# Reordering the work of all engines from the rotary stage to the up projection, with zero matmuls in two gaps and an earlier clear of a query buffer

### What is the reference?

```python
h = rmsnorm(x, norm_mix_pre)
q, k, v, u = split(h @ w_in)                       # 8 heads x 64, and u: 4 groups x 128
q, k = rope(q), rope(k)
y_attn = moba_attention(q, k, v)                   # own block (causal) + top-3 past blocks by q . mean(k)
y_pool = (trailing_means(u) - u) @ w_pool + b_pool # per group; then times pool_scale
x = x + rmsnorm(concat(y_attn, y_pool) @ w_out, norm_mix_post)
h = rmsnorm(x, norm_ffn_pre)
gate, val = split(causal_conv3(h @ w_up) + conv_b)
out = x + rmsnorm((silu(gate) * val) @ w_down, norm_ffn_post)
```

### Which lines change?

The lists of TensorE, ScalarE, VectorE and GpSimd are replaced from the early projections to the first up-projection units; most edits swap neighbours or split a group of `p`, `P`, `Q`, `U` or `O` matmuls and interleave its parts with others. The matmuls of the layer stay the same in number and shape. Zero matmuls are 10 ahead of `T2` (2 before) and 24 behind it (none before). `zq1` stands behind `rs3` instead of `rs7`, and waits for the fourth root instead of the eighth. As `ks` may now come ahead of the `km` that reads the same buffer, it waits for it.

```diff
-        W62@0 T0@1 W15@0 T1@2 W2@0 V0:0-4@3 W1@0 V0:4-6 W6@0 V1:0-2@4 V0:6 V1:2-5 V0:7 V1:5-8 W2@0 T2@0 V0:8-11 V1:8-11
+        W62@0 T0@1 W15@0 T1@2 W2@0 V0:0-4@3 W1@0 V0:4-6 W6@0 V1:0-2@4 V0:6 V1:2-5 V0:7 V1:5-8 W10@7 T2@0 W24@7 V0:8-11 V1:8-11
...
-        p69 V13:5-8 U5:6-8 s73@2 gT2 p70 s74@0 U6:0@4 p71 s75@1 U6:1-5 s76@2 s77@0 s78@1 U6:5-8 U7:0@5 s79@2 U7:1 s80@0
-        U7:2 s81@1 U7:3-5 s82@2 U7:5-8 P1.0:0-6@6 P1.1:0-6@7 P1.2:0-6@4 V14@5 P1.0:6-8 P1.1:6-8 P1.2:6-8 P1.3:0-7@5
...
+        p68:1-4 p69:0-3 s72@1 p69:3 V13:5-8 U5:7 s73@2 gT2:0 p70:0 gT2:1-3 p70:1-4 s74@0 U6:0@4 s75@1 U6:1 gT2:3 p71
+        U6:2-5 s76@2 s77@0 s78@1 U6:5-8 U7:0@5 s79@2 U7:1 s80@0 U7:2 s81@1 U7:3-8 P1.0:0@6 s82@2 P1.0:1-3 P1.1:0@7
+        P1.0:3 P1.1:1-3 P1.0:4-6 P1.1:3-5 P1.2:0-3@4 P1.1:5 P1.2:3-6 V14@5 P1.2:6 P1.0:6-8 P1.1:6-8 P1.2:7 P1.3:0-7@5
...
     "dve": """
-        r0.3 ks0.0 r1.0 km0.0 ks0.1 r1.1 km0.1 ca4.1 ca4.3 ca4.4 ca4.6 r1.2 r1.3 r2.0 ca5.1 ca5.3 ca5.5 ca5.7 r2.1 r2.2
+        r0.3 ks0.0 r1.0 km0.0 ks0.1 r1.1 ca4.4 km0.1 r1.2 ca4.1 ca4.6 ca4.3 ca5.7 ca5.1 ca5.5 r1.3 ca5.3 r2.0 r2.1 r2.2
...
     "pool": """
-        mh rv0 rs0 rv1 rs1 rv2 rs2 rv3 rs3 rv4 rs4 rv5 rs5 rv6 rs6 rv7 rs7 zq1 pb wp ib0 ib1 st0.0 st0.1 mv0.0 mv0.1 st1.0
+        mh rv0 rs0 rv1 rs1 rv2 rs2 rv3 rs3 zq1 rv4 rs4 rv5 rs5 rv6 rs6 rv7 rs7 pb wp ib0 ib1 st0.0 st0.1 mv0.0 mv0.1
...
                 elif name == "zq":
                     for c in range(8):
                         pool.wait_ge(*cast[(1, c)])
-                    pool.wait_ge(*rooted[NP - 1])
+                    pool.wait_ge(*rooted[3])
                     pool.memset(MEM[64:72, aQT + 2048:aQT + 4096], 0.0).then_inc(zeros_set[1].sem, 1)
...
                     dve.wait_ge(*staged[(u, s)])
+                    if u > 0:
+                        dve.wait_ge(*key_sums[(u - 2, s)])
                     dve.tensor_reduce(out=ksum[:, s, :], in_=stg[u % 3][s].rearrange("p (j n) -> p j n", j=2), axis=AX.X,
```

More of the change, by code:

```diff
@@ new lines @@
+        Q2.0:0@3 V7:7 Q2.0:1-8 Q2.1@0 Q3.0:0@4 Q3.1:0@7 Q3.0:1-4 fold6.1:0@2 Q3.1:1-4 Q3.0:4-8 Q3.1:4-8 Q4.0:0-4@6
+        Q4.1:0@5 fold6.0:0-2@1 fold6.2:0@3 fold6.0:2-4 fold6.1:1 Q4.0:4-6 fold6.1:2 Q4.0:6-8 fold6.2:1-4 fold6.1:3
+        fold6.3@0 Q4.1:1-8 Q5.0@4 Q5.1:0-2@7 fold7.0:0-2@1 fold7.1:0@2 fold7.2:0@3 fold7.0:2 fold7.1:1 fold7.0:3
+        fold7.1:2 Q5.1:2-4 fold7.2:1 Q5.1:4 fold7.2:2-4 fold7.3@0 fold7.1:3 Q5.1:5-7 U0:0-4@6 Q5.1:7 s0@1 U0:4-10 s1@2
+        U0:10-13 s2@0 U0:13-15 U1:0-2@3 U0:15 s3@1 U1:2-5 s4@2 s5@0 U1:5-14 s6@1 U1:14-16 U2:0-3@5 s7@2 U2:3-5 s8@0 s9@1
@@ new lines @@
+        U2:5-7 p0:0@3 U2:7 p0:1-4 p1:1-3 U2:8 p1:3 p2:2 U2:9 p2:3 s10@2 U2:10-12 p3 U2:12-16 U3:0-6@6 p4:0@3 U3:6-10
+        p4:1-4 s11@0 s12@1 U3:10-12 p5 p6:2 U3:12 p6:3 p7 U3:13-16 Q6.0:0@4 s13@2 s14@0 Q6.0:1-3 p8:0@3 s15@1 p8:1-4
+        p9:1-3 Q6.0:3 p9:3 Q6.0:4 s16@2 p10 s17@0 Q6.0:5-7 s18@1 p11 Q6.0:7 s19@2 Q6.1:0-3@7 s20@0 s21@1 Q6.1:3 s22@2
+        Q6.1:4-6 p12@3 p13 p14 p15 Q6.1:6-8 V8:0-7@5 p16@3 p17 p18 s23@0 p19 V8:7 s24@1 V9:0-5@6 s25@2 V9:5 s26@0 V9:6
+        s27@1 V9:7 Q7.0:0-2@4 p20@3 p21 p22:2 Q7.0:2 p22:3 Q7.0:3-5 s28@2 Q7.0:5 p23 s29@0 s30@1 Q7.0:6-8 Q7.1:0-2@7
@@ new lines @@
+        s31@2 Q7.1:2 p24@3 s32@0 p25 p26 s33@1 Q7.1:3 s34@2 p27 Q7.1:4-7 s35@0 Q7.1:7 s36@1 s37@2 p28@3 P0.0:0@5 P0.0:2
+        p29:1-3 P0.2:0@4 p29:3 p30 p31 s38@0 P0.0:3-8 P0.1:0@6 P0.1:2-7 P0.2:2-5 P0.1:7 P0.2:5-8 s39@1 s40@2 P0.3:0@7
+        P0.3:2-6 p32@3 p33 p34 p35 p36 s41@0 p37 p38:0-3 V10:0@5 p38:3 V10:1-4 p39 s42@1 s43@2 V10:4-6 s44@0 Q8.0@6
+        Q8.1@4 p40@3 p41 p42 p43 p44:0-3 Q9.0:0-5@6 s45@1 Q9.0:5-7 Q9.1:0@4 Q9.0:7 Q9.1:1-5 s46@2 Q9.1:5-7 p44:3 p45:0-3
+        Q9.1:7 s47@0 P0.3:6 s48@1 V10:6-8 p45:3 P0.3:7 p46:0 s49@2 p46:1-4 Q10.0@6 Q10.1@5 s50@0 Q11.0:0-7@7 Q11.1:0@4
@@ new lines @@
+        s91@2 U9:0-4@6 s92@0 s93@1 s94@2 U9:4-8 s95@0 Q15.0:0@4 Q15.1:0-4@7 Q15.0:1-8 Q15.1:4-7 gate3:0@5 p88:0-2@3
+        gate3:1 p88:2-4 p89 p90 p91 Q15.1:7 p92 p93 p94 s96@1 p95 s97@2 s98@0 U10:0-4@6 s99@1 U10:4 s100@2 U10:5 U11:0@4
+        U10:6 s101@0 s102@1 U10:7 U11:1-3 gate3:2 s103@2 U11:3 gate3:3-12 p96:0@3 gate3:12-16 p96:1-4 s104@0 p97 s105@1
+        p98 p99 U11:4 p100:0-2 s106@2 p100:2-4 p101 p102 p103 s107@0 p104:0 s108@1 p104:1-4 p105 U11:5 s109@2 U11:6
+        s110@0 U11:7 p106 P2.0:0-2@7 p107 P2.0:2 P2.1:0-2@6 s111@1 P2.0:3 P2.1:2 s112@2 P2.1:3-5 P2.0:4 P2.1:5 s113@0
@@ new lines @@
+        P2.2:0-2@4 P2.1:6-8 P2.2:2 P2.0:5 s114@1 P2.0:6-8 P2.2:3 p108:0@3 P2.2:4-7 p108:1-3 s115@2 p108:3 p109 p110
+        P2.2:7 p111 s116@0 p112:0-2 P2.3:0-2@7 p112:2-4 s117@1 p113 p114 p115:0-2 s118@2 p115:2-4 P2.3:2 s119@0 gT3 p116
+        P2.3:3-5 s120@1 p117 P2.3:5-8 s121@2 p118 V15:0-2@6 s122@0 p119:0-3 O0:0@4 p119:3 O0:1-7 p120:0-3@3 s123@1
+        s124@2 p120:3 p121 s125@0 p122:2 V15:2-4 s126@1 V15:4 s127@2 p122:3 V15:5 s128@0 V15:6 p123 p124 p125 p126:0-2
+        s129@1 U12:0@7 p126:2-4 p127:0-2 s130@2 V15:7 p127:2-4 p128 s131@0 p129 U12:1 s132@1 p130:0-3 s133@2 U12:2
@@ new lines @@
+        p130:3 U12:3 p131:0-3 s134@0 O0:7 p131:3 U12:4 O0:8 U12:5 O0:9-14 p132:0@3 O0:14-16 p132:1-4 p133 U12:6 U13:0@6
+        p134:2 s135@1 s136@2 s137@0 U13:1-4 s138@1 p134:3 U13:4-6 U12:7 s139@2 s140@0 U13:6-8 p135 p136 p137 p138:0-2
+        s141@1 p138:2-4 U14:0@7 s142@2 p139 p140:0-3 U14:1 p140:3 s143@0 s144@1 p141 U14:2 s145@2 p142 O1:0-2@4 p143
+        O1:2-15 p144:0-2@3 O1:15 p144:2 s146@0 p144:3 p145 s147@1 s148@2 U14:3-6 U15:0@6 U14:6-8 s149@0 s150@1 U15:1-4
+        s151@2 U15:4-7 p146 s152@0 s153@1 U15:7 P3.0:0-3@7 p147 s154@2 p148 p149 p150 p151:0-3 s155@0 p151:3 p152 s156@1
@@ new lines @@
+        p153:0-2 O2:0@4 p153:2-4 O2:1-3 p154:0 P3.0:3-5 p154:1-4 s157@2 O2:3 s158@0 p155 O2:4-6 s159@1 O2:6-8 s160@2
+        O2:8 p156:0@3 s161@0 s162@1 p156:1-4 O2:9-11 p157 p158 s163@2 O2:11 p159 s164@0 p160 p161:0-3 s165@1 p161:3 p162
+        O2:12-14 s166@2 p163:0-2 P3.0:5 s167@0 p163:2-4 p164 O2:14-16 p165:0-2 P3.0:6 s168@1 P3.1:0@6 p165:2 P3.0:7
+        P3.1:1 s169@2 p165:3 p166 P3.1:2-6 p167:0 P3.1:6 p167:1-4 P3.2:0-4@7 s170@0 P3.1:7 P3.2:4-8 s171@1 s172@2 P3.3@6
+        p168:0@3 s173@0 p168:1-4 s174@1 p169:1-3 s175@2 p169:3 p170:2 s176@0 O3:0@6 p170:3 O3:1 s177@1 O3:2 p171 p172
@@ new lines @@
+        p173 p174 p175 p176 s178@2 s179@0 s180@1 p177 O3:3-6 p178:0-3 s181@2 p178:3 O3:6-8 s182@0 p179:0-3 s183@1
+        O3:8-11 s184@2 s185@0 s186@1 O3:11 p179:3 O3:12-15 s187@2 O3:15 O4:0@4 p180@3 p181 p182 p183 p184 p185 p186:0-3
+        s188@0 p186:3 s189@1 p187 s190@2 O4:1-5 s191@0 p188 O4:5-7 p189 s192@1 p190 s193@2 s194@0 p191:0-3 O4:7 p191:3
+        O4:8-11 s195@1 O4:11 s196@2 O4:12 s197@0 s198@1 O4:13 p192@3 p193 O4:14 s199@2 p194 O4:15 s200@0 O5:0-2@6 s201@1
+        p195 O5:2 s202@2 O5:3-5 p196:0 O5:5 p196:1-4 p197:0-3 O5:6-8 p197:3 p198 p199 p200 s203@0 p201 s204@1 s205@2
@@ new lines @@
+        p202:0-3 O5:8-10 p202:3 p203:0 O5:10 s206@0 p203:1-4 O5:11 p204 s207@1 p205:0-2 s208@2 p205:2-4 O5:12-14 s209@0
+        p206 O5:14-16 s210@1 p207 O6:0@4 s211@2 O6:1-4 s212@0 O6:4-6 s213@1 O6:6 s214@2 p208@3 s215@0 p209 O6:7-9 p210
+        s216@1 p211 p212 p213 O6:9 s217@2 p214 p215:0 s218@0 p215:1-4 O6:10-12 p216 s219@1 s220@2 p217 s221@0 p218:0-3
+        O6:12 p218:3 O6:13 s222@1 p219:0-3 O6:14 p219:3 s223@2 p220:0-2 O6:15 p220:2-4 s224@0 p221:0 O7:0@6 p221:1-3
+        s225@1 p221:3 p222 O7:1-3 p223 s226@2 s227@0 O7:3 s228@1 O7:4-6 s229@2 O7:6-10 p224@3 s230@0 s231@1 p225
@@ new lines @@
+        s257@1 s258@2 p255:0 O10:0@4 p255:1-4 O10:1-5 s259@0 O10:5-8 s260@1 Y1@3 s261@2 s262@0 O10:8-12 s263@1 p256@3
+        p257 p258 p259 p260 p261 O10:12 p262 s264@2 s265@0 p263 s266@1 O10:13-16 O11:0@6 s267@2 p264 p265 s268@0 O11:1
+        s269@1 p266 O11:2-7 s270@2 p267 O11:7 s271@0 p268:0-2 O11:8 s272@1 p268:2-4 p269:0-2 O11:9 p269:2-4 s273@2 p270
+        O11:10 s274@0 p271 O11:11-13 s275@1 O11:13 s276@2 O11:14 s277@0 O11:15 s278@1 p272@3 F0:0@4 s279@2 p273 s280@0
+        p274 p275 F0:1 p276 p277 F0:2 p278 s281@1 p279:0-3 F0:3-7 p279:3 s282@2 F0:7 p280:0-2 s283@0 p280:2-4 s284@1
@@ new lines @@
+        p281 F0:8 p282 s285@2 F0:9-11 p283:0 s286@0 p283:1-3 F0:11 p283:3 s287@1 p284 s288@2 p285 F0:12 s289@0 p286
+        F0:13-15 p287 s290@1 F0:15 s291@2 F1:0-2@6 s292@0 F1:2 Y2:0@3 F1:3-5 s293@1 F1:5-8 s294@2 Y2:1-3 s295@0 F1:8
+        Y2:3 s296@1 F1:9-12 p288@3 p289 p290 p291 p292 p293 s297@2 p294 F1:12 p295 s298@0 F1:13 s299@1 p296 s300@2 p297
+        F1:14 p298:0 F1:15 p298:1-4 s301@0 s302@1 p299:0-2 F2:0@4 p299:2-4 s303@2 p300 F2:1-6 s304@0 p301 F2:6-8 s305@1
+        p302 F2:8 p303 s306@2 F2:9 s307@0 F2:10-12 s308@1 F2:12 s309@2 s310@0 F2:13-15 p304@3 p305 F2:15 s311@1 p306:2
@@ new lines @@
+        F3:0-2@6 p306:3 F3:2-4 p307 p308 s312@2 p309 p310 s313@0 F3:4-6 p311 s314@1 F3:6 s315@2 p312 p313:0 s316@0
+        p313:1-4 F3:7 p314:0-2 F3:8 p314:2-4 s317@1 s318@2 p315 F3:9 s319@0 p316 F3:10-12 p317:0 F3:12 p317:1-4 F3:13-15
```

(54 more changed lines are left out.)

170 lines of the change are left out of this document (38 added, 132 removed).

### What does the profiler show before the change?

One profiled execution on the slowest core, in us unless ns is written; L12 is line 12 of the kernel. 1 busy time (PEld: TensorE's weight loads), 2 busy tenths in 40 slices (PEclk: granted clock), 3 DMA queues, 4 the chain that ended last, 5 costly groups with the idle time before them and its releaser, 6 DMA issues.

```text
span 767.8 us, 15600 instructions; the slowest of 8 cores (766.4 to 767.8 us)
## 1 busy us (share of the span) xinstructions
PE 749.0 (98%) x4738; PEld 377.1 (49%) x4738; DVE 464.4 (60%) x695; ACT 386.0 (50%) x619; POOL 333.9 (43%) x438
## 2 busy tenths in 40 slices
PE   7899999999999999999999999999999999999996
PEld 6546545555555555444444444444444444444443
DVE  3787685662545665688887770422777777772223
ACT  4648647367789899544545440211545544441112
POOL 1367653442567872567755461100344344321000
PEclk9899999999999999999999999999999999999999
...
GB/s 249 326 263 178 107 204 182 57 93 69 130 153 223 162 197 125 110 152 163 165 196 130 112 124 86 96 179 109 111 83 80 67 74 84 0 1 55 110 82 83
DMA packets 63072, 99.25 MB, mean 129 GB/s; under 512 B 35856, under 2 KB 41872, under 8 KB 61968
## 3 DMA queue, kind: packets, MB, share of 16 engines
...
...
HBM read 100.60 MB, written 16.78 MB: 153 GB/s over the span
## 4 chain that ended last, share of the span: by engine, by line
PE 91%; issue 2%; DMA 2%; POOL 1%; DVE 1%; ACT 1%; SPq 0%; DVEq 0%; ACTq 0%; POOLq 0%
PE ps L1350 39%; PE ps L1364 20%; PE ps L1301 7%; PE ps L1234 7%; PE ps L1222 6%; PE ps L1336 6%; PE ps L1314 4%; DMA MEM<-w_vu 2%; POOL MEM L673 1%; PE ps L1282 0%; ACT MEM L892 0%; SPq L530 0%; POOL MEM L667 0%; DVE MEM L974 0%; POOL MEM L730 0%
## 5 line engine op out<-in xcount | busy, mean ns | idle before, releaser
L1350 PE MATMUL ps<-MEM 128*128 128x512 bf16 x1408 | 310.4, 379 | 0.4 <-issue 0.4
L945 DVE SCALAR_TENSOR_TENSOR MEM<-ps,MEM 128x1023 f32<-128x1023 f32 (+1 forms) x176 | 225.0, 1281 | 76.1 <-ACT MEM L918 68.3
L673 POOL TENSOR_TENSOR MEM<-MEM 128x1024 bf16<-128x1024 f32 (+4 forms) x97 | 192.7, 1993 | 148.8 <-DVE MEM L1127 77.5
L1350 PEld LDWEIGHTS ps<-MEM 128*128 128x128 bf16 x1408 | 137.0, 98 | 162.3 <-issue 0.9
L918 ACT ACTIVATE MEM<-ps,MEM 128x1024 f32<-128x1024 f32 x88 | 105.9, 1203 | 149.2 <-PE ps L1350 148.0
L892 ACT ACTIVATE MEM<-ps 128x512 bf16<-128x512 f32 (+1 forms) x320 | 150.2, 543 | 45.7 <-PE ps L1301 30.8
L1364 PE MATMUL ps<-MEM 128*128 128x512 bf16 (+2 forms) x726 | 152.3, 373 | 0.0
L1364 PEld LDWEIGHTS ps<-MEM 128*128 128x128 bf16 x726 | 70.2, 98 | 82.1
L831 ACT ACTIVATE MEM<-ps 128x1024 f32<-128x1024 f32 (+3 forms) x34 | 33.2, 976 | 138.4 <-PE ps L1364 122.2
L1301 PE MATMUL ps<-MEM 72*128 72x512 bf16 (+1 forms) x320 | 99.8, 348 | 0.6 <-ACT MEM L892 0.2
L663 POOL TENSOR_SCALAR MEM<-MEM 128x1 f32<-128x1 f32 x63 | 16.4, 261 | 168.2 <-ACT MEM L831 159.9
...
## 6 DMA issues: line engine op xcount, KB each, us to landing
...
```

The costliest lines, as they stand in the source:

```text
L673: return pool.tensor_tensor(out=out, in0=a, in1=b, op=op)
L945: return dve.scalar_tensor_tensor(out=out, in0=src, scalar=weight, in1=acc, op0=ALU.mult, op1=ALU.add)
L1350: ins = pe.matmul(bk[b + tb], lhsT=wu[n % 6][:, c, half * 128:(half + 1) * 128], rhs=HY[:, c, g * 1024 + tb * 512:g * 1024 + tb * 512 + 51 ...
```

### What were the times without the change?

| | before |
|---|---|
| device time, median of 3 runs (us) | 769.73 (769.1 to 770.67) |
| the profiled execution's own time (us) | 769.47 |
| its span on the slowest core (us) | 767.8 (cores: 766.4 to 767.8) |
| TensorE matmuls busy (us, share of span) | 749.0, 98% |
| VectorE busy | 464.4, 60% |
| ScalarE busy | 386.0, 50% |
| GpSimd busy | 333.9, 43% |
| chain that ended last: TensorE's share | 91% |
| mean granted TensorE clock, core 0 | 0.995 |

### What was predicted before the run?

TensorE was taken to bound the kernel almost everywhere. From 769.7 us, 2.2 us at the start and 0.9 us in the mixed stage were subtracted, giving 766.6 us, with a range of 764.2 to 769.6 us.

### Faster or slower?

The kernel now needs 2.2% more time.

| | before | after |
|---|---|---|
| device time, median (us) | 769.8 (769.1 to 770.67) | 785.63 (785.23 to 788.48) |
| ratio to before, 95% interval | | 1.0216 [1.0193, 1.024] |
| the profiled execution's own time (us) | 769.47 | 788.48 |
| its span on the slowest core; spread of the cores (us) | 767.8; 766.4 to 767.8 | 786.8; 779.7 to 786.8 |

The change makes the kernel 15.8 us slower, and the cores, which agreed within 1.4 us, now lie 7 us apart. The profiled execution is the longest of the four. From its page: the span, then busy time of TensorE with its share, and the shares of the chain that ended last.

What follows compares the result with a forecast made beforehand.

Steps and rivals of the forecast that it cites:

- What bounds the kernel: TensorE bounds it almost everywhere, always busy from 320 to 728 us; gains only where it is idle or slow.
- The start: Zero matmuls fill two TensorE gaps (about 2 us), earlier clear frees VectorE's scaling (about 1.5 us); 2.2 us kept.
- they can only remove small waits: Mixed stage, 80 to 320 us: exchanges move single matmuls, each costing the same, removing only small waits; 0.9 us gain.
- other waits may arise: Mixed stage, 80 to 320 us: reason given for counting no more than 0.9 us of gain; no size given.
- The rival that was named: At the start: 24 zero matmuls at the low clock take 5.5 us in a 3.0 us gap; 772 us; slower 0.13.
- the 5.4 us of idle time: Mixed stage, 80 to 320 us: TensorE's idle time, 240 - 234.57, of which 0.9 us was counted as gain.

### Why was the prediction wrong?

It forecast 766.6 us, a gain of 3.1 us; the time was 785.63 us, a loss of 15.8.

**What bounds the kernel: right.** TensorE bounds it, before and after, and the time after 320 us did not move (463.5 and 463.8 us from the 310th score to the last down projection).

**The start: right in its mechanism, half of it in size, and then lost.** The forecast kept 2.2 us for the zero matmuls and the earlier clear. Alone in the kernel before they gave 1.0 us (768.32 against 769.32 us, ratio 0.9987 [0.9972, 1.0001]), a gain that the interval does not quite set apart from none. Each cause behaved as forecast: the clock at 21 to 25 us went from 0.50 to 1.00, eleven matmuls from 2.50 to 1.36 us, and the scaling of a tile from 2.25 to 0.74 us once the memset no longer ran beside it. The memset had ended at 30.48 + 1.80 = 32.28 us and the scaling at 32.83, so most of its time was a wait. The Trainium skill, page "SBUF — State Buffer", section "SBUF: two separate sides", says that GpSimd and a VectorE operation in a two-port mode share one pair of ports under an exclusive lock, where the one that starts later is blocked and not merely slowed; the trace agrees, as the scaling started 0.10 us behind the memset and ended 0.55 us behind it.

Why the size was half is shown in part. The forecast was sized on core 0. There the clock stood at 0.50 for 6.8 us (19.0 to 25.8 us), on five other cores for 3.4 us; on two cores it did not fall, and on the same two the memset met no scaling. And on the median core the first query projection came 2.7 us earlier (30.0 instead of 32.7 us) but the first score only 1.3 us; that the weights' transfers and casts would take a part of the gain had been forecast.

In the full change even this gain was gone at the first score. It came at 64.0 us, and at 62.5 us in a run that differs only behind it, against 62.4 in the kernel before and 61.1 with the zero matmuls and the clear alone. Casts and matmuls that need a later transfer had been put ahead of ones that need an earlier one. On the slowest core TensorE waited 4.64 us from 44.5 us on for a cast whose data had been there since 40.1, and the clock then stood at 0.50 until 55 us. With VectorE's old order around the choice of the top-3 blocks (the main cause, below) the kernel took 777.66 us; with the old orders of TensorE, ScalarE and VectorE up to the first score too, 774.16 us.

**The step that failed: "they can only remove small waits".** The forecast gave the exchanges between engines 0.9 us as a gain, with the reason that each matmul still costs what it did. It allowed that "other waits may arise", but only as a reason to keep the gain small, and gave them no price. It priced the matmuls and not the lists. Each engine does its list in just the written order, so an exchange also decides who waits behind whom. In place of the 0.9 us of gain, the stretch from the first to the 310th score took 245.8 instead of 233.7 us on the median core: TensorE's idle time in it grew from 5.4 to 11.0 us, and for 6.8 us the clock stood at 0.50, where it had been 1.00 throughout. Two exchanges in VectorE's list cost half of the result, and the forecast priced neither.

**The main cause: VectorE's choice of the top-3 blocks came too late in its list.** VectorE chooses these blocks, by 32 maxima, for two of the four query groups. For one group a copy that waits for TensorE was put ahead of the maxima; for the other the maxima were put between the reciprocal and the multiply that frees the bank of the products. VectorE stood idle for 2.82 and 2.47 us, then did 2.27 us of maxima, and TensorE waited 2.24 and 1.75 us for the bank. Both waits stand on all eight cores. On the profiled core the clock fell to 0.50 within 1.6 us after them, for 6.5 and 3 us; on all cores it fell after the first-named wait, and on four after the other. With VectorE's order in these two groups alone put back, the kernel took 777.66 us instead of 785.63: 8.0 of the 15.8 us, and neither clock drop was there on any core. The traces place 6.5 us of this between the first and the 310th score (239.3 instead of 245.8 us): 3.5 us less idle time, and an estimated 3.4 us of clock, half of the 6.8 us. In the changed kernel's profiled run, the slowest of its four, the first score also came 1.5 us later, ahead of anything that this edit touches. The Trainium skill, page "PSUM — Partial Sum Buffer", section "Engine vs sequencer instructions", says that the queues of ScalarE, VectorE and GpSimd are strictly first in, first out; the trace agrees: the input of the maxima was complete at 173.92 us, and the first of them ran at 177.35, behind the copy.

**The other half.** With VectorE's order in the two groups put back, GpSimd's old list gave another 2.5 us (775.16): masks of the attention stood behind units of the output stage, and TensorE waited for the masks. The old start gave 3.5 us (774.16). All three together gave 773.77 us, not 771.7: the stretch of scores was again 2.3 us shorter with GpSimd's old list, but the first score came 1.5 us later, which is no more than two runs with the same lists differ by. What is left over the kernel before, 1.0051 [1.0034, 1.0068], lies in the new orders of TensorE, ScalarE and VectorE behind the first score; which of the three it is stays open. It is not that single matmuls cost more: among the scores, the intervals of up to 0.28 us between weight loads (one for every matmul) did not grow in sum (218.7 us before, 214.2 with all three put back), the longer ones did (14.9 and 22.7 us). TensorE's new list with the old lists of the three other engines took 780.4 us, but waits arose there that neither kernel has, so its own share can't be read from that.

**The rival that was named did not come.** The 24 zero matmuls took 2.78 us at the full clock, not 5.5 us at the low one. The strongest way to the other side was a different one, and 0.13 was too small a chance for it: a change of hundreds of orders on four engines has many places to make a wait, and the 5.4 us of idle time bound only the gain there, not the loss.
